# Expert phases of a decoder trunk: the down slot of each three between the two up slots, and a job's sums split ahead of the last up slot's results

## The diff under test

In a paired phase the first three slots stay up, up, down; each later three is up, down, up. The loads follow the new order. ScalarE and VectorE split the job's sums (`y_high`, `y_low`) at the last chunk, c = 6, ahead of their work on the last up slot's results, where they had done it at the end of the phase. TensorE runs the down slot between the two up slots; the place of `folded` is unchanged.

```diff
     def up_slot(c, h, u, paired):
 
-        return (3 if paired else 2) * (2 * c + h) + u
+        q = 2 * c + h
+        return 3 * q + (2 * u if q else u) if paired else 2 * q + u
...
     def down_slot(d, paired):
-        return 3 * d + 2 if paired else d
+        return 3 * d + (1 if d else 2) if paired else d
...
+            def y_high():
+                act.wait_ge(s_gc, i * 2 + (down + 1))
+                for h in range(2):
+                    if h == 0:
+                        act.wait_ge(s_y, i * 2 + (9 + down + 1))
+                    else:
+                        used(down_slot(DOWN_SLOTS - 1, paired))
+                    a(y_hi[:, h * 512:(h + 1) * 512], B[2 + h][:, :], ACT.Copy, scale=gcol[:, down:down + 1]).then_inc(s_yh, 1)
+
...
                 elif up == 0:
-                    split(last + AHEAD)
+                    split(last + (2 if c == 6 and paired else AHEAD))
+                    if c == 6 and paired:
+                        y_high()
...
                 else:
-                    split(last + AHEAD)
+                    split(last + (2 if c == 6 else AHEAD))
+                    if c == 6:
+                        y_high()
                     used(last)
                     a(av[:, c % 2, :], B[1][:, :], ACT.Copy).then_inc(s_bu, 1)
...
             split(length - 1 + AHEAD)
-            if down is not None:
-                act.wait_ge(s_gc, i * 2 + (down + 1))
-                for h in range(2):
-                    if h == 0:
-                        act.wait_ge(s_y, i * 2 + (9 + down + 1))
-                    else:
-                        used(length - 1)
-                    a(y_hi[:, h * 512:(h + 1) * 512], B[2 + h][:, :], ACT.Copy, scale=gcol[:, down:down + 1]).then_inc(s_yh, 1)
+            if up is None:
+                y_high()
...
                     split(last + 1)
                     if c:
                         low_b(c - 1, 0)
-                    split(last + AHEAD)
+                    split(last + (2 if c == 6 else AHEAD))
+                    if c == 6:
+                        y_low()
...
                     for u in range(2):
                         if m:
                             gu(i, first + up_slot(c, h, u, paired), 2 * m + u, B[h], up)
+                        if u == 0 and m and down is not None:
+                            down_part(i, first + down_slot(m, paired), m, down)
                     if h == 0 and c and up == 0:
                         turned(c - 1, up_plus)
                     if m == 0 and up == 1:
                         turned(6, 0)
-                if down is not None:
+                if down is not None and (up is None or m == 0):
                     down_part(i, first + down_slot(m, paired), m, down)
                 if h == 1 and up == 1:
                     folded(c)
```

More of the change, by code:

```diff
@@ L286, in phase_loads @@
         def phase_loads(i, first, up, down):
[L288 to L295, removed]
+            paired = up is not None
+            places = {first + down_slot(d, paired): (down, UP_SLOTS + d) for d in range(DOWN_SLOTS)}
+            if paired:
+                for s in range(UP_SLOTS):
+                    places[first + up_slot(s // 4, s // 2 % 2, s % 2, True)] = (up, s)
+            for n in range(first, first + len(places)):
+                e, s = places[n]
+                load(n, job_slot(bass.ds(e, 1), s), 1, i * (2 * JOB_SLOTS))
         def expert(col):
@@ L1308, in updates, with y_low @@
                     v.tensor_tensor(xv, xv, B[6 + half][:, :], ALU.add).then_inc(s_xu, 1)
+            def y_low():
+                dve.wait_ge(s_gc, i * 2 + (down + 1))
+                for h in range(2):
+                    dve.wait_ge(s_yh, i * 4 + (2 * down + h + 1))
+                    v.scalar_tensor_tensor(y_lo[:, h * 512:(h + 1) * 512], B[2 + h][:, :], gcol[:, down:down + 1],
+                                           y_hi[:, h * 512:(h + 1) * 512].bitcast(F32), ALU.mult, ALU.subtract).then_inc(s_yl, 1)
             for m in range(DOWN_SLOTS):
@@ L1322, in phase @@
                 elif up == 0:
-                    split(last + AHEAD)
+                    split(last + (2 if c == 6 and paired else AHEAD))
                     if c == 0 and down == 1:
                         low_b(6, 0)
+                    if c == 6 and down is not None:
+                        y_low()
                     product_a(c)
```

## What the kernel has to compute

```python
def moe_swiglu(h, w_router, w_gu, w_down):
    def fn(t):
        logits = (t @ w_router).astype(jnp.float32)
        top_v, top_i = lax.top_k(logits, TOP_K)              # 2 of 8
        top_w = jax.nn.softmax(top_v, axis=-1)
        gate = jnp.sum(jax.nn.one_hot(top_i, N_EXPERTS) * top_w[..., None], axis=1)
        gu = jnp.einsum('nd,edf->nef', t, w_gu)              # 1024 -> 2 x 3584
        act = jax.nn.silu(gu[..., :FFN_EXPERT]) * gu[..., FFN_EXPERT:] * gate[..., None]
        return jnp.einsum('nef,efd->nd', act, w_down)        # 3584 -> 1024
    return token_block_map(fn, h)
```

## Baseline

| | |
|---|---|
| median of 3 runs | 1455.18 us (1450.33 to 1463.61) |
| the profiled execution | 1452.3 us, span 1450.3 us |
| PE busy | 1401.9 us (97%) |
| DVE busy | 1181.4 us (81%) |
| ACT busy | 1016.9 us (70%) |
| HBM read | 429.40 MB |
| chain that ended last | PE 92%, DVE 3%, ACT 2%, DMA 2%, issue 1% |

### Profiler output for the unedited kernel

How to read it: one execution, slowest core, us unless ns; L and a number is a source line. 1 busy time by engine, 2 the same in 40 slices (tenths; PEclk the granted TensorE clock), 3 DMA queues, 4 the chain that set the end, 5 groups by cost and what they waited for, 6 DMA issues and landing times.

```text
span 1450.3 us, 19007 instructions
## 1 busy us (share of the span) xinstructions
PE 1401.9 (97%) x6994; PEld 1154.4 (80%) x6994; DVE 1181.4 (81%) x1067; ACT 1016.9 (70%) x1040; POOL 39.0 (3%) x95
## 2 busy tenths in 40 slices
PE   7999899999999989999999999999999999999996
PEld 6987788888985468788888878888878888878874
DVE  6845554546757758899999999999999999999987
ACT  5545544435547845788887888887888888788875
POOL 7000000001000000000000000000000000000000
PEclk9999999999999988999999999999999999999999
DMA  7543455554720035899999999999999999999985
GB/s 305 175 166 124 164 185 183 176 193 147 249 100 30 1 131 229 327 371 422 405 414 397 390 405 397 407 413 396 391 404 389 412 414 394 392 410 389 421 360 232
DMA packets 59706, 431.67 MB, mean 298 GB/s; under 512 B 6624, under 2 KB 6624, under 8 KB 7520
## 3 DMA queue, kind: packets, MB, share of 16 engines
q1 hardware_dynamic: 59472, 429.95, 75.9%
q10 hardware_dynamic: 144, 0.52, 0.1%
HBM read 429.40 MB, written 1.05 MB: 297 GB/s over the span
## 4 chain that ended last, share of the span: by engine, by line
PE 92%; DVE 3%; ACT 2%; DMA 2%; issue 1%; POOL 0%; DVEq 0%; POOLq 0%; ACTq 0%; SPq 0%
PE bank L1395 19%; PE bank L1397 19%; PE bank L1396 19%; PE bank L1787 7%; PE bank L1788 6%; PE bank L1806 3%; PE bank L1849 3%; PE bank L1807 3%; PE bank L1678 2%; PE bank L1704 2%; DVE w_lo L1272 1%; DMA raw<-in_moe 1%; PE bank L1758 1%; PE bank L1688 1%; PE bank L1836 1%
## 5 line engine op out<-in xcount | busy, mean ns | idle before, releaser
L1272 DVE TENSOR_TENSOR w_lo<-raw,w_hi 128x2048 fp32r<-128x2048 f32 x332 | 748.7, 2286 | 45.6 <-ACT w_hi L706 42.8
L706 ACT ACTIVATE w_hi<-raw 128x2048 fp32r<-128x2048 f32 x332 | 631.6, 1919 | 132.1 <-PE bank L1397 62.7
L1395 PE MATMUL bank<-w_hi,ht_hi 128*128 128x512 f32 (+1 forms) x768 | 298.8, 389 | 2.0 <-DVE ht_lo L840 2.0
L1397 PE MATMUL bank<-w_hi,ht_lo 128*128 128x512 f32 (+1 forms) x768 | 296.2, 386 | 0.0
L1396 PE MATMUL bank<-w_lo,ht_hi 128*128 128x512 f32 (+1 forms) x768 | 295.8, 385 | 0.0
L811 DVE TENSOR_TENSOR w_lo<-raw,w_hi 128x2048 fp32r<-128x2048 f32 x74 | 168.9, 2288 | 112.9 <-ACT w_hi L418 112.8
L418 ACT ACTIVATE w_hi<-raw 128x2048 fp32r<-128x2048 f32 x74 | 141.5, 1919 | 105.6 <-PE bank L1397 105.4
L1787 PE MATMUL bank<-w_hi,ht_hi 128*128 128x512 f32 x448 | 177.4, 396 | 1.4 <-DVE w_lo L1272 1.4
L1788 PE MATMUL bank<-w_lo,ht_hi 128*128 128x512 f32 x448 | 174.8, 390 | 0.0
L1395 PEld LDWEIGHTS bank<-w_hi,ht_hi 128*128 128x128 f32 x768 | 144.4, 188 | 31.1 <-issue 1.4
L1397 PEld LDWEIGHTS bank<-w_hi,ht_lo 128*128 128x128 f32 x768 | 144.3, 188 | 29.3
(11 more groups left out here) (314 smaller groups left out, 1678.3 us busy)
## 6 DMA issues: line engine op xcount, KB each, us to landing
raw<-in_moe SPq DMA_DIRECT2D x336, 1024.0 KB, 7.4
raw<-in_wts SPq DMA_DIRECT2D x71, 1024.0 KB, 4.9
xs<-in_x SPq DMA_DIRECT2D x2, 512.0 KB, 4.2
out<-xn SPq DMA_DIRECT2D x2, 512.0 KB, 2.6
pk<-in_packed SPq DMA_DIRECT2D x1, 517.0 KB, 6.0
g1b<-in_norm_ffn ACTq DMA_DIRECT2D x1, 512.0 KB, 4.5
gfb<-in_norm_final SPq DMA_DIRECT2D x1, 512.0 KB, 10.6
```

What stands on the lines that cost most here:

```text
L706: a(w_hi[:, n % SPLIT, :], raw[:, n % RAW, :], ACT.Copy).then_inc(s_hi, 1)
L1272: v.tensor_tensor(w_lo[:, n % RAW, :], raw[:, n % RAW, :], w_hi[:, n % SPLIT, :].bitcast(F32), ALU.subtract).then_inc(s_lo, 1)
L1395: mm(out_, sh, mh, start=first, stop=False)
L1397: return mm(out_, sl, mh, start=False, stop=last)
```

## Measured

Change in run time: +3.4%.

The kernel after the change takes 1507.23 us (median of 4 runs, 1490.95 to 1511.62) against 1452.76 us before (4 runs, 1447.01 to 1463.61). The ratio is 1.0342 with a 95% interval of 1.0298 to 1.0386: slower by 3.4%, some 54 us, more than twice the 24 us that were forecast. The profiled execution after took 1505.5 us, with a span of 1503.7 us.

The account below looks back on a forecast made before the run. The prediction took TensorE to bound the expert phases. It summed 1455 + 23 (24 folds) + 6 (four folds at c = 6) - 4 (smoother order) = 1480 us and predicted 1479 us, range 1465 to 1492 us.

Parts of the forecast that it names:

- the 24 us that were forecast: Whole kernel: from 1455 us to a predicted 1479 us, nearly all of it from folds waiting on TensorE.
- the mechanism that the prediction named: Phases with up = 1: the fold directly follows the last up slot, so TensorE waits for ScalarE's copy of bank 1.
- The wait of one fold, taken as 0.95 us: Phases with up = 1: TensorE waits 0.95 us for ScalarE's split and copy; 24 folds give 23 us.
- The fold of the last chunk, taken as 1.6 us: Four folds at c = 6: the sums' split, about 0.65 us, also precedes the copy; 1.6 us each, 6 us.
- The phases with up = 0 lose nothing: Phases with up = 0: three slots stay ahead of their transposes, so the loss is nothing.
- the range that was given: Whole kernel after the change: 1465 to 1492 us around the predicted 1479 us.
- The gain of 4 us from a smoother order: Expert phases: smoother slots and earlier-split sums save 3.4 us of waits for split weights and some restarts, say 4 us.
- in place of 29: Folds in phases with up = 1: 23 us for 24 of them plus 6 us for the four at c = 6.
- The way to the other side that the prediction named: TensorE: the even order runs matmuls closer together, largely making up the folds' waits; 1450 us, no separate chance given.

## Afterwards

### Why the prediction was wrong

The main cause, and the mechanism that the prediction named, is the fold: the matmuls by which TensorE adds up the two halves of an up slot's results, 28 times, once for each of seven chunks in each of four phases with up = 1. It needs ScalarE's copy of bank 1, and in the new order it stands right behind the up slot that fills that bank, where a down slot of 12 matmuls had hidden the copy. In the profiled execution TensorE's gaps ahead of the 28 folds grew from 0.6 to 35.4 us. With the old order of slots kept and only the fold moved ahead of the down slot, the kernel took 1511.61 us against 1453.76; with the new order and the fold moved behind the next up slot, it took 1466.76 us instead of 1507.23. The direction and the mechanism of the fold were right. The forecast of 1479 us was some 28 us short of 1507.23, because its sum put two costs at nothing, the clock and the gathers, and took the folds too small:

- **The wait of one fold, taken as 0.95 us, was 1.33 us on average in the first six chunks.** The fixed part was read rightly: the last matmul's start, 0.4 us to the copy, 0.6 us of copy and 0.1 us to the fold, which is a gap of 0.89 us. The prediction took the split ahead of the copy to be just in time and left the late transfers without a price, though ScalarE's 36.8 us of waits for transfers stood in the profile. One fold that waited 2.16 us stood behind such a split, which had waited 0.60 us for its transfer. With ScalarE's copy put ahead of the split every fold waited 0.89 to 1.03 us, and the sum fell from 35.4 to 25.2 us.
- **The fold of the last chunk, taken as 1.6 us, was 0.89 us.** At c = 6 the change puts no split between the sums and the copy, which the diff says and the prediction overlooked; the sums' split was over at 756.18 us in the job below, before the copy could start:

```profile
754.93 1.25 ACT L733 ACTIVATE y_hi<-bank,gcol 128x512 fp32r<-128x512 f32 x2
...
756.38 0.39 PE L1804 MATMUL bank<-w_lo,ht_hi 128*128 128x512 f32 x1
756.81 0.60 ACT L773 ACTIVATE av<-bank 128x512 f32<-128x512 f32 x1 [0.63 <-PE bank L1804]
757.30 1.90 ACT L707 ACTIVATE w_hi<-raw 128x2048 fp32r<-128x2048 f32 x1
757.51 1.08 PE L1865 MATMUL bank<-fold,sg 128*128 128x64 f32 x8 [0.73 <-issue]
```

- **"The phases with up = 0 lose nothing" was wrong.** The transposes do lose nothing, but the gather of the next job (matmuls that pick its tokens) waits in both kinds of phase for a copy that ScalarE makes behind the last up slot: six gaps of 1.27 to 1.69 us, 9.0 us in all, where before there were none. The prediction does not name the gather. With the fold alone moved away the kernel was 13.0 us slower than before, and with the gather moved as well it took 1452.48 us, ratio 0.9993 (0.9967 to 1.0019).
- **The clock was left out.** Over the whole execution the mean granted clock was 0.978, 0.973, 0.972 and 0.987 in the four runs after, and 0.980 to 0.989 in 17 runs of before. The span times (1 - clock) is an estimate of the time lost: 33.8 us after and 22.7 before on average, 36.9 and 23.3 at the medians, so 11 to 14 us more. What is left of the span is 1465.0 to 1470.6 us in the four runs after, 38.4 us above before on average, which agrees with the 39.5 us of waits counted in the traces. The run at 0.987 took 1490.95 us, within the range that was given, and the other three lay above it. Single executions differ for other reasons too: the profiled one after lost 6.1 us before the expert phases began, at 44.4 us of 1.2 GHz against 34.1, and with the fold moved behind the next up slot that same code had 51.2 us of it.
- **The gain of 4 us from a smoother order came, but mostly elsewhere than forecast.** The waits for split weights, 3.4 us before, were 1.8 us after. The scatters' intervals shrank by 4.3 us without the effect of the clock, most of it at one place: in the last paired phase TensorE had waited 2.9 us for the low part of the sums, `y_lo`, and no longer does. That the size fits is luck in part.

In numbers: folds 34.8 us in place of 29, gathers 9.0 in place of 0, clock 11 to 14 in place of 0, and a gain at the scatters of 4.3 in place of 4. That gives 51 to 53 us of the 54.5 by which the medians differ.

The way to the other side that the prediction named, matmuls that run closer together, was not seen: they kept their distance of about 0.23 us.

### What to carry to other kernels

When TensorE is the bound, a reordering is judged by what now stands directly ahead of each instruction that waits for another engine. Go through all of them, the rare ones too: here the round trip from matmul to copy to matmul cost 0.9 us bare and up to 2.5 us with a queued pass ahead of the copy, 28 times. Keep one block of independent matmuls between producer and consumer; moving the fold and the gather behind the next up slot was enough to win the whole loss back. On the engine that copies, put the copy that the bound engine waits for ahead of work that is meant for later and may itself wait for a transfer. Where TensorE is the bound and the granted clock differs from run to run, multiply each span by it before comparing: here the spans of the changed kernel's four runs lay 19.8 us apart, and these products 5.6 us.

The Trainium skill, "Perfetto Trace Analysis", section "Optimization Strategy", advises to look for the gaps on the engine that limits and to find the semaphore behind each. This trace agrees, with one caution: the profile booked 28.5 us of the fold's waits as "issue", and only the copy's row, ending 0.10 us before the fold, shows what was waited for.

### What the runs showed of the hardware that was not expected

Waits of two microseconds on TensorE cost more than their own length, since the granted clock often fell with them. In the kernel after, around the fold that waited 2.16 us and started at 921.73 (busy time of each engine in windows of 5 us):

```profile
920.00:925.00 5.00, 3.27 (x18) 3.20 (x19) 4.66 (x3) 3.54 (x3) 0.00 (x0) 0.77 1.02 433
925.00:930.00 5.00, 5.00 (x14) 3.85 (x14) 0.97 (x1) 0.21 (x1) 0.00 (x0) 0.54 0.51 213
930.00:935.00 5.00, 4.23 (x19) 3.19 (x17) 3.16 (x3) 4.46 (x5) 0.00 (x0) 1.00 0.77 270
```

The clock goes to 1.2 GHz for 6.8 us (the granted clock stands behind the busy time of POOL: 0.77 and 0.54 of full speed on average over the two windows), 14 matmuls are done in 5 us instead of some 22, and the DMA share falls to 0.51; the queue that issues the loads waited for TensorE meanwhile, 9.5 us at the longest. All three such stretches in the expert phases of this trace begin within about 1.5 us of the start of a fold that had waited 2.14 to 2.22 us; another fold that waited 2.48 us was followed by none. The kernel before has one such stretch, 6.8 us from 1403.56 on, and it begins in the longest wait of its expert phases:

```profile
1404.25 0.80 PE L1912 MATMUL bank<-y_hi,selt 128*128 128x512 f32 x1 [2.88 <-DVE y_lo L1354]
```

With the fold and the gather moved there was no such stretch in the expert phases, and in the old order with the fold ahead of the down slot there were 37.5 us of them. The runs agree. In the two kernels with folds that waited about 2 us and more, the mean granted clock was 0.964 to 0.987 in eight runs, 0.975 on average. In the other four kernels it was 0.980 to 0.991 in 40 runs, 0.984 to 0.986 on average, even where all 28 folds waited 0.9 us. So the low clock goes with the long waits in the runs as in the traces. What decides in a single case is not shown: that kernel of 0.9 us waits had two low stretches of 3.4 us as well, and with the fold ahead of the down slot two began behind folds that had waited 1.22 and 1.36 us.

The Trainium skill, "TensorE: Matmul & The Clock Gate", section "Terms", puts the penalty at the time spent throttled times (1 - K/N), K/N being the granted share of the clock; that is half of the time at the lower of the two levels. By that rule the 17.1 us cost an estimated 8.5 us. The trace agrees: distances of 0.43 us between matmuls at 1.2 GHz against 0.23 us at 2.4 GHz.
